# Giving each core one request group: six cores for the prompt's rows, two for the sample's

**Profiler page.** How to read it: one execution, slowest core, us unless ns; L and a number is a source line. 1 busy time by engine, 2 the same in 40 slices (tenths; PEclk the granted TensorE clock), 3 DMA queues, 4 the chain that set the end, 5 groups by cost and what they waited for, 6 DMA issues and landing times.

```text
span 1024.5 us, 10594 instructions; the slowest of 8 cores (999.9 to 1024.5 us)
## 1 busy us (share of the span) xinstructions
PE 863.0 (84%) x4215; PEld 427.2 (42%) x4215; DVE 276.5 (27%) x624; ACT 232.9 (23%) x445; POOL 39.5 (4%) x79
## 2 busy tenths in 40 slices
PE   6889999999999999999999977766667667666665
PEld 6866555675454555555653422222222222211111
DVE  5827314231355232232223321111111111100001
ACT  6514323343312222222111112111111111100000
POOL 1100010240000000000200000000000000000000
PEclk9998888888999999999999999999999999999998
DMA  8999769998989999999999999999999999999994
GB/s 256 329 333 322 232 213 284 317 302 243 282 274 328 318 304 316 304 322 316 329 335 342 339 324 337 346 333 339 344 345 337 344 340 335 343 334 337 344 338 156
DMA packets 48522, 320.56 MB, mean 313 GB/s; under 512 B 5905, under 2 KB 6368, under 8 KB 11864
## 3 DMA queue, kind: packets, MB, share of 16 engines
q1 hardware_dynamic: 46312, 312.63, 92.1%
q0 software_dynamic: 2160, 7.25, 2.3%
HBM read 316.36 MB, written 3.49 MB: 312 GB/s over the span
## 4 chain that ended last, share of the span: by engine, by line
PE 52%; DMA 42%; DVE 3%; SPq 1%; ACT 1%; issue 1%; DVEq 0%; ACTq 0%
PE bank L640 49%; DMA w_raw<-in_w_pairs 30%; DMA w_raw_more<-in_w_pairs 6%; DMA w_raw_late<-in_w_pairs 4%; PE bank L643 2%; DMA w_raw<-in_w 2%; DVE w_lo L1241 1%; SPq L601 1%; DVE score L1479 0%; ACT w_hi L990 0%; SPq L590 0%; DVE score L1491 0%; DVE h_tokens L1580 0%; DVE top L1489 0%; SPq L606 0%
## 5 line engine op out<-in xcount | busy, mean ns | idle before, releaser
L640 PE MATMUL bank<-w_raw,x_own_gained 128*44 128x512 f32 x672 | 166.4, 630 | 0.0
L640 PE MATMUL bank<-w_raw,h_gained 128*44 128x512 f32 x432 | 104.8, 605 | 48.7 <-DMA w_raw<-in_w_pairs 48.6
L1241 DVE TENSOR_TENSOR w_lo<-w_raw,w_hi 128x1024 fp32r<-128x1024 f32 (+1 forms) x74 | 88.1, 1196 | 95.4 <-ACT w_hi L990 94.5
L990 ACT CAST w_hi<-w_raw 128x1024 fp32r<-128x1024 f32 (+1 forms) x74 | 74.3, 1013 | 59.4 <-DMA w_raw<-in_w 31.6
L640 PE MATMUL bank<-w_hi,x_hi 128*128 128x512 f32 (+2 forms) x192 | 76.3, 398 | 5.1 <-DVE w_lo L1241 4.8
L640 PE MATMUL bank<-w_raw,y_product 128*42 128x512 f32 x224 | 53.7, 599 | 29.3 <-DMA w_raw<-in_w_pairs 29.3
L1397 DVE SCALAR_TENSOR_TENSOR conv<-u,conv_cols,conv 128x42 f32<-128x42 f32 x88 | 17.2, 258 | 225.9 <-ACTq L1111 225.9
L640 PEld LDWEIGHTS bank<-w_raw,h_gained 128*44 128x44 f32 x432 | 23.9, 120 | 118.8 <-DMA w_raw<-in_w_pairs 57.3
L640 PEld LDWEIGHTS bank<-w_raw,x_own_gained 128*44 128x44 f32 x672 | 39.1, 123 | 79.7 <-issue 75.6
L640 PE MATMUL bank<-w_hi,x_lo 128*128 128x512 f32 (+2 forms) x192 | 71.5, 372 | 0.0
L640 PE MATMUL bank<-w_lo,x_hi 128*128 128x512 f32 (+2 forms) x188 | 69.9, 372 | 0.0
(11 more groups left out here) (329 smaller groups left out, 1071.1 us busy)
## 6 DMA issues: line engine op xcount, KB each, us to landing
w_raw<-in_w_pairs SPq DMA_DIRECT2D x222, 1024.0 KB, 12.9
w_raw_more<-in_w_pairs SPq DMA_DIRECT2D x34, 1024.0 KB, 19.6
w_raw_late<-in_w_pairs SPq DMA_DIRECT2D x26, 1024.0 KB, 21.3
w_raw<-in_w SPq DMA_DIRECT2D x15, 512.0 KB, 16.1
w_raw<-in_w SPq DMA_DIRECT2D x8, 344.0 KB, 13.5
x_raw<-in_xT SPq DMA_DIRECT2D x2, 1024.0 KB, 13.8
mem_raw<-in_memT SPq DMA_DIRECT2D x3, 512.0 KB, 11.0
mem_kT<-in_cache_mem_kT POOLq DMA_DIRECT2D x1, 1024.0 KB, 12.4
```

The lines of the kernel that those rows point to most:

```text
L640: return pe.matmul(out, lhsT, rhs, start=first, stop=last)
L990: act.copy(whi[:, n % NH, 0:FLOATS[u]], raw_of(u)).then_inc(s.w_hi, 1)
L1241: dve.tensor_tensor(lo_of(u), raw_of(u), f32(whi[:, n % NH, 0:FLOATS[u]]), ALU.subtract).then_inc(s.w_lo, 1)
```

**Starting point.**

| | before |
|---|---|
| timed, median of 3 | 1012.99 us |
| profiled execution, span of the slowest core (core 7) | 1024.5 us |
| spans of all cores in it | 999.9 to 1024.5 us |
| TensorE matmul busy | 863.0 us (84%) |
| VectorE busy / ScalarE busy / GpSimd busy | 276.5 / 232.9 / 39.5 us |
| bytes moved, mean rate | 320.56 MB, 313 GB/s |
| chain of waits, by engine | PE 52%, DMA 42%, DVE 3% |

**Computes.**

```python
def mixer(x, pos, past, mstate, mem_k, mem_v, topk, g_mix, w_in, ...):
    xn = rmsnorm(x, g_mix)
    (mq, mk, mv, mo, mi, mf, aq, ak, av, iq, ik, iw, cq, gt) = split_in(xn @ w_in)
    # A: matrix memory over all earlier tokens: mk, mv, gates mi, mf
    # B: sparse attention: indexer picks topk keys among past + ak of all tokens
    # C: cross-attention of cq into 256 memory tokens (mem_k, mem_v)
    merged = jnp.sum(gates * proj, axis=2)
    return merged @ w_out, (k_new, v_new, ki_new), new_mstate

mkv = rmsnorm(mem_prompt, g_mem) @ w_mem_kv           # memory keys/values of the prompt
a, ... = mixer(xp, pos_p, None, zero_state, mk_p, mv_p, topk_p, *lw)              # prompt, 256 rows
a, ... = mixer(xs, pos_s, past, mstate, cache_mem_k, cache_mem_v, topk_s, *lw)    # sample, 64 rows
# then, for each group: h = x + a; h + conv_ffn(rmsnorm(h)); final rmsnorm
```

**Modification.** Cores 0 to 5 each take 43 prompt rows, cores 6 and 7 each take 43 sample rows (the last core of a group overlaps its neighbour), with 2 halo rows: 45 rows instead of 44. All cores run one program on other data. The context is 256 tokens wide on all: the prompt's, or the sample's padded with zero rows; the third tile is gone. Keys for the sparse attention are 256 cached and 256 new (before 256 + 256 + 64). Memory keys and values are the projection plus the cached ones: on prompt cores the cache is zero, on sample cores the memory tokens are zero; the sum costs two more VectorE operations for the keys and is part of the scaling for the values. Each of cores 0 to 3 stores a quarter of the memory keys and values, where before each core stored all. The ring of weight buffers has 16 places instead of 12, and the second ring, over the tokens' space, 8 instead of 10.

```diff
-T = TP + TS
+T = TP
-RP, RS = TP // CORES + HALO, TS // CORES + HALO
-R = RP + RS
+PROMPT_CORES = 6
+RF = 43
+R = RF + HALO
-KEYS = TP + PAST + TS
-TILES = ((0, P), (P, P), (2 * P, T - 2 * P))
+KEYS = PAST + T
+TILES = ((0, P), (P, P))
-NR, NH = 12, 5
+NR, NH = 16, 5
-NX, NA = 10, 4
+NX, NA = 8, 4
...
     for n in range(CG):
-        if n:
-            end = max(end, job("mem_v", n - 1).last)
+        end = max(end, job("mem_v", n).last)
...
-                    if j.kind == "ctx":
-
-                        mm(row_block(j), xs[:, kt_, :], h, kt_ == 0, False)
-                        last = mm(row_block(j), xs[:, kt_, :], l, False, kt_ == j.nk - 1)
...
-                    last.then_inc(s.sample_lo, 1)
-                    return
...
+                if j.kind == "mem_v":
+
+                    for t in range(2):
+                        c = slice(j.i * NC, j.i * NC + NC)
+                        last = dve.scalar_tensor_tensor(vm[:, t, c], G[j.banks[t]][:, :], vm_[:, 2, t:t + 1], vc[:, t, c], ALU.mult, ALU.add)
+                    last.then_inc(s.mem_v_out, 1)
+                    return
...
+                new.then_inc(s.mem_k_new, 1)
+                dve.wait_ge(s.mem_k_new, j.i + 1)
+                four = slice(4 * j.i, 4 * j.i + 4)
+                dve.tensor_tensor(kmT[:, four, :], kmT[:, four, :], kc[:, four, :], ALU.add).then_inc(s.mem_k_out, 1)
...
+                    pool.dma_start(o["mem_k"], kmT[:, :, 0:MSTORE]).then_inc(s.out_mem, 16)
+                    pool.dma_start(o["mem_v"], vm[0:MSTORE, 0, :]).then_inc(s.out_mem, 16)
...
+def own_first(core):
+    if is_sample(core):
+        return (core - PROMPT_CORES) * (TS - RF)
+    return min(core * RF, TP - RF)
```

More of the change, by code:

```diff
@@ L81, in __init__ @@
         self.length = nk // self.tiles
-        self.width = {"own": 1, "mem_k": 2, "mem_v": 2, "ctx": 3}[kind]
+        self.width = {"own": 1, "mem_k": 2, "mem_v": 2, "ctx": 2}[kind]
         self.units = []
@@ L183, in places @@
     last, a_used = job("mv", 1).units, job("out", 3).last
-    x_used = [last[n] for n in (1, 3, 5, 7, 1, 3, 5, 7, 3, 7)]
-    until = [NU] * NR + [job("down").last] * 3 + [NU] * 2 + [job("out").first - 1] * (NX - 5) + [NU] * NA
+    x_used = [last[n] for n in (1, 3, 5, 7, 1, 3, 5, 7)]
+    until = [NU] * NR + [job("down").last] * 3 + [NU] + [job("out").first - 1] * (NX - 4) + [NU] * NA
     held = [None] * NR + x_used + [a_used] * NA
@@ L188, in places @@
     slot, before, times = {}, {}, {}
-    pairs = ([(n, n + 1) for n in range(0, NR, 2)] + [(NR, NR + 1), (NR + 3, NR + 4), (NR + 5, NR + 6), (NR + 7, NR + 8)]
-             + [(n, n + 1) for n in range(NR + NX, NR + NX + NA, 2)])
+    pairs = [(n, n + 1) for n in range(0, NR + NX + NA, 2)]
     for u in range(NU):
@@ L298, in schedule @@
     u = wide_chain(u, [(1, ("row_cols", 0)), (2, ("own_rows", 0)), (2, ("decays", 0))])
-    for t in range(4):
+    for t in range(2):
         put(u + 1 + t, ("decay_add", t))
+    for t in range(3):
         put(u + 2 + t, ("decay_exp", t))
-    u += 6
+    u += 5
     u = wide_chain(max(u, job("mk", 1).last + 2), [(1, ("k_turn", h), ("k_turn", h + 1)) for h in range(0, MH, 2)])
-    u = wide_chain(max(u, turn_at[job("mq", 1)] + 1), [(1, ("a_scores", n)) for n in range(3)])
+    u = wide_chain(max(u, turn_at[job("mq", 1)] + 1), [(1, ("a_scores", n)) for n in range(2)])
     u = chain(u + 2, [[("k_weights", 0)]], 1)
@@ L470, in layer @@
         over = Region(r.off, REST)
-        Dp, qi = over("decays", [3, MH, R2]), over("q_inter", [MH, R])
-        DEi, cs = over("decays_inter", [MH, R2]), over("C_state_T", [MH, P + 1])
+        Dp, qi = over("decays", [2, MH, R1]), over("q_inter", [MH, R])
+        DEi, cs = over("decays_inter", [MH, R1]), over("C_state_T", [MH, P + 1])
         SD = Dp[:, :, :, 0:R]
@@ L551, in lo_of, with row_block, token_rows @@
             return part_of(u, wlo, wlo_x, wlo_a)
-        C_HEADS_OF, C_STEP = (range(4), (0, 1), (2, 3)), (32, 64, 64)
-        C_ROWS = (3 * 32 + RS, 64 + RP, 64 + RP)
         def c_parts(n):
[L558 to L567, removed]
+            in_ = M[1][:, 2 * P:4 * P].rearrange("p (d e c) -> p e d c", d=2, e=2)[:, :, :, 0:R]
+            return bst[2][:, 4 * n:4 * n + 4, :].rearrange("p (e d) c -> p e d c", e=2), in_
+        def row_block(j, t):
             return G[j.banks[t]][:, 0:j.cols]
-        def token_rows(j, t, n):
-            in_ = row_block(j, t)[0:n, :]
+        def token_rows(j, t):
+            in_ = row_block(j, t)
             if j.name == "mv":
-                return vt[0:n, t, 4 * j.i:4 * j.i + 4, 0:P], heads(in_, 4)
-            return {"ak": ak, "av": av, "mk": kt}[j.name][0:n, t, j.i * NC:j.i * NC + j.cols], in_
+                return vt[:, t, 4 * j.i:4 * j.i + 4, 0:P], heads(in_, 4)
+            return {"ak": ak, "av": av, "mk": kt}[j.name][:, t, j.i * NC:j.i * NC + j.cols], in_
         def steps_of(eng_stages, t):
@@ L728, in sums @@
                     pe.wait_ge(s.c_done, CG)
-                    for t in range(3):
+                    for t in range(2):
                         last = mm(M[1][:, t:t + 1], xcsq[:, t * P:t * P + P], one)
@@ L766, in c_scores @@
                     pe.wait_ge(s.t_read, 2)
-                    pe.wait_ge(s.mem_cache_in, 32)
                     pe.wait_ge(s.inv, 3)
                 else:
-                    pe.wait_ge(s.mem_k_out, n)
                     pe.wait_ge(s.c_exp, n)
-                q, w = cqT[:, :, :].rearrange("p h t -> p (h t)"), C_STEP[n]
+                pe.wait_ge(s.mem_k_out, n + 1)
+                q = cqT[:, :, :].rearrange("p h t -> p (h t)")
                 for d in range(2):
[L774 to L778, removed]
+                    for e in range(2):
+                        h, cols = 2 * n + e, R if e else 64
+                        at = (2 * h + d) * R
+                        last = mm(M[0][64 * e:64 * e + cols, 0:NMEM], q[:, at:at + cols], kmT[:, 2 * h + d, :], d == 0, d == 1)
                 last.then_inc(s.c_scored, 1)
@@ L793, in c_values @@
                     pe.wait_ge(s.c_rows, n)
-                    pe.wait_ge(s.ctx_out, job("mem_v", n - 1).n + 1)
-                v, w = vm if n else vc, C_STEP[n]
+                pe.wait_ge(s.mem_v_out, n + 1)
                 for t in range(2):
-                    for e, h in enumerate(C_HEADS_OF[n]):
-                        cols = w if h < C_HEADS_OF[n][-1] else RP if n else RS
-                        last = mm(M[2][w * e:w * e + cols, 0:256], cpT[:, t, w * e:w * e + cols], v[:, t, h * 256:h * 256 + 256], t == 0, t == 1)
+                    for e in range(2):
+                        h, cols = 2 * n + e, R if e else 64
+                        last = mm(M[2][64 * e:64 * e + cols, 0:256], cpT[:, t, 64 * e:64 * e + cols], vm[:, t, h * 256:h * 256 + 256], t == 0, t == 1)
                 last.then_inc(s.c_valued, 1)
@@ L846, in index @@
                     q = slice(64 * e, 64 * e + 64)
-                    mm(M[e][0:H2, :], iqd[q, n, :], ikT[q, 0:NC])
-                for e in range(2):
-                    q = slice(64 * e, 64 * e + 64)
-                    if e:
-                        pe.wait_ge(s.logits_new, n + 1)
-                    mm(M[2][0:H2, e * CH:e * CH + CH], iqd[q, n, :], ikT[q, NC:KEYS]).then_inc(s.logits if e else s.logits_new, 1)
+                    last = mm(M[e][0:H2, :], iqd[q, n, :], ikT[q, :])
+                last.then_inc(s.logits, 1)
             def q_scores(g):
@@ L861, in q_scores @@
                 q = aqT[:, 2 * g:2 * g + 2, :].rearrange("p h t -> p (h t)")
-                mm(M[0][0:H2, :], q, akT[:, g // 2, 0:NC])
-                mm(M[1][0:H2, 0:CH], q, akT[:, g // 2, NC:KEYS]).then_inc(s.q_scored, 1)
+                mm(M[0][0:H2, :], q, akT[:, g // 2, :]).then_inc(s.q_scored, 1)
             def q_turn(g):
                 pe.wait_ge(s.q_prob, g + 1)
-                for t in range(5):
-                    n = P if t < 4 else CH
-                    last = turn_(M[2][0:n, t * H2:t * H2 + H2], qp[0:H2, t * P:t * P + n])
+                for t in range(4):
+                    last = turn_(M[2][:, t * H2:t * H2 + H2], qp[0:H2, t * P:t * P + P])
                 last.then_inc(s.q_turned, 1)
@@ L873, in q_values @@
                 pe.wait_ge(s.q_pT, g + 1)
-                pe.wait_ge(s.ctx_out, job("av").n + 1)
+                pe.wait_ge(s.ctx_out, job("av").n - 1)
                 c = slice(g // 2 * P, g // 2 * P + P)
-                v = [av[:, t, :] for t in range(2)] + [vcache[:, t, :] for t in range(2)] + [av[0:CH, 2, :]]
-                for t in range(5):
-                    n = P if t < 4 else CH
-                    last = mm(M[1][:, 0:H2], v[t][:, c], qpT[0:n, t, :], t == 0, t == 4)
+                v = [vcache[:, t, :] for t in range(2)] + [av[:, t, :] for t in range(2)]
+                for t in range(4):
+                    last = mm(M[1][:, 0:H2], v[t][:, c], qpT[:, t, :], t == 0, t == 3)
                 last.then_inc(s.q_valued, 1)
@@ L904, in decays @@
```

(121 more changed lines are left out.)

314 lines of the change are left out of this document (122 added, 192 removed).

**Effect.** Change in run time: -3.3%.

The changed kernel takes 982.85 us, the median of 4 runs (977.34 to 987.17), against 1013.1 us: ratio 0.9673, 95% interval 0.9603 to 0.9743. That is 30 us less. Measured again on another chip beside 7 runs of the kernel before, it took 977.76 us against 1021.2 us, ratio 0.963 (0.9526 to 0.9734).

A forecast was written before the change was run, and what follows sets the result against it. The prediction took TensorE to bound the kernel until about 512 us and the loads, at about 339 GB/s, after it. From 1013 us it took 43 us of gain and gave back 10 us for imperfect overlap: 980 us, range 966 to 996 us.

The forecast's parts named there:

- 43 us of TensorE work: From 205 to 512 us: sample tile matmuls and shorter small work removed, about 43 us of TensorE out of 307 us.
- imperfect overlap: From 205 to 512 us: own units alternate with dense ones, so about 10 us is taken off the gain.
- What bounds the stretch before the change: Until about 512 us TensorE is busy at nine tenths or more in every slice, while loads run below their rate.
- That the loads are the next limit, at 339 GB/s: From 205 to 512 us: loads at 339 GB/s would take 264 us, TensorE about 260 us; possible gain 43 us.
- No cost of the new eviction: Memory stage, before 205 us: the added VectorE sums are a few microseconds beside an engine with room.
- the rival way to a slower kernel: Memory stage: values' eviction on VectorE and later cross-attention delay weight splits and stall TensorE; about 1020 us, slower: 0.04.
- 39 us of TensorE work for the sample tile: Context projections from about 205 us: 128 wide matmuls removed, 29 us, and 64 narrower ones, about 10 us.
- 4 us for the small work: From 205 to 512 us: shorter transposes, scores and state products give some 4 us more of TensorE.
- Before 205 us nothing large changes: Before 205 us: the memory projection stays and added VectorE sums are a few microseconds, so nothing large changes.
- the larger ring and the missing stores: From 205 to 512 us: four more ring buffers (2 MB) loaded ahead and about 1.5 MB of memory stores gone.
- The rate before the change, 303 GB/s from 205 to 512 us: In the twelve slices from 205 to 512 us the loads moved on average 303 GB/s, 93 MB.

**Why the time came near the forecast, and which steps of it failed.**

The forecast was 980 us. It took 43 us of TensorE work out of the stretch from 205 to 512 us, which TensorE bounded, found that the loads could follow by 43 us too, and took 10 us off for imperfect overlap. Measured: 982.85 us against 1013.1 us. The mechanism holds; the time fits because terms of the sum cancel.

**What bounds the stretch before the change: held.** The forecast took TensorE as the limit up to 512 us. With 168 of the sample tile's 192 matmuls left out of the kernel before, and nothing else changed, it took 1004.5 us against 1022.9 us on the same chip, 18 us less. From 205 to 512 us its loads then ran at 333 GB/s instead of 313, and TensorE's share of the chain of waits in that stretch went from 91% to 67%.

**That the loads are the next limit, at 339 GB/s: held.** From 205 to 512 us the rate rose from 313 to 337 GB/s and the DMA share from 0.94 to 1.00; the chain of waits went from 52% TensorE and 42% loads to 33% and 60%. This is why 34 us of matmuls brought only 18 us.

**No cost of the new eviction: held.** The added sums of the memory keys and values on VectorE were the rival way to a slower kernel. TensorE waits 0.6 us, once, for the memory values after the change, and 10.0 us instead of 7.2 us, once, for the split of the memory weights (core 0).

**39 us of TensorE work for the sample tile: held.** From start to start the tile's 192 matmuls took 39.1 us in the kernel before; 192 of the same widths put back into the changed kernel took 38.2 us there. In busy time they show as 30 us only.

**4 us for the small work: too small by a factor of four.** The small work (scores, transposes and states of 64 more keys, one round of cross-attention less) is 147 matmuls and 16 us from start to start, 0.11 us each. The forecast had looked at no row for this term. All that left TensorE is thus 55 us, not 43 (in busy time 52 us on one core, 842.2 to 790.1 us). The sum did not feel it much, since the loads set the new time of the stretch.

**"Before 205 us nothing large changes": failed.** The loads moved 314 instead of 302 GB/s up to 205 us (mean of six cores), 2.5 MB or 7 us at 340 GB/s, a quarter of what was gained by rate. The forecast had put the larger ring and the missing stores into the sum, but into the stretch after 205 us. With the ring back at 12 places (beside the matmuls), the rate up to 205 us fell from 316 to 305 GB/s and the time rose by 10 us, against 6 us forecast for 2 MB; with every core storing all memory keys and values again it rose by another 6 to 7 us, against 4.4 us.

**The rate before the change, 303 GB/s from 205 to 512 us: read from a slowed core.** The row it came from is that of core 7 in an execution in which that core's clock was 0.81 to 0.83 between 100 and 250 us, and it took 1024.5 us. Cores 0 to 5 of the same execution, whose clock was not lowered, moved 313 GB/s. The difference is 3 MB, or 9 us. The forecast counted these 9 us as room for the loads and took them off a base of 1013 us, though that time comes from executions 11 us shorter than the profiled one.

**10 us for imperfect overlap: not there.** The loads ran at 337 of the assumed 339 GB/s, with a DMA share of 1.00; what is missing is 2 us. So these 10 us took back the 9 us that the slowed core had put in too much. That the forecast lies 3 us from the measured time is luck to this extent.

**The main cause, then.** From 205 to 512 us TensorE was the limit and the loads waited for it. The change took work from TensorE, the sample tile's 39 us above all, until the loads became the limit: leaving out 168 of the tile's matmuls alone brings the loads there from 313 to 333 GB/s and the kernel 18 us, while the whole change brings 337 GB/s. The rest of the gain is on the side of the loads, mostly before 205 us: four more places in the ring of weight buffers, and 2.4 MB fewer bytes. Of the 39 us between the two kernels measured side by side on one chip (973.2 and 1012.0 us), the sample tile's matmuls account for 9 us when put back alone, the ring for 10 us more, the stores for 6 to 7 us more, and the rest for 13 us. The same matmuls are worth more from the other end, since there nothing else had been taken from TensorE. That the small work carries most of the last 13 us is argued from its 16 us of TensorE time and was not isolated; 0.8 MB fewer bytes (2.4 us) and a second ring with two places fewer are in that step too.

The Trainium skill, "Perfetto Trace Analysis", section Identifying the Most-Contended Engine, warns that TensorE's busy share is no good measure of how close it runs to its roofline, since pipelined matmuls look smaller in the trace. The rows agree: 38 us of matmuls put back raised the busy time by 30 us. And from 205 to 512 us core 2's TensorE is busy 300.97 us before and 287.25 us after, 98% and 94%, while the limit changed hands; the DMA share, 0.94 and 1.00, showed it.

**What to carry to other kernels.**

Where two limits take turns, sum what a change does to each and for each stretch, and expect a part to be worth more when it is done alone than when it is taken from the finished kernel: 168 of the matmuls were worth 18 us when left out of the kernel before, and 192 of them 9 us when put back into the finished kernel. Before adding up a forecast, see that its rates and its base time come from cores in the same state of the clock: one slowed core was worth 9 us here. Places for loads to run ahead can be worth more than their bytes once: four places of 512 KB, 6 us of load time, were worth 10 us here, most of it before 205 us. Price matmuls by the distance of starts and not by busy time, small ones by their count and not by their columns, and stores by the moment in which they fall.

**What was not expected of the hardware.**

- Small matmuls are hardly cheaper than some of the large ones: 147 of them, most of 64 columns or rows, took 16 us from start to start, 0.11 us each. Of the context's matmuls those of 256 columns took 0.12 us each, those of 344 columns 0.16 us and those of 512 columns 0.23 us.
- Busy time hides a part of added work: 192 matmuls that TensorE needed 38 us for, from start to start, raised its busy time by 30 us (793.6 to 824.0 us).
- Two chips differ by 1%: the kernel with the matmuls back took 991.9 us on one and 982.4 us on the other, with the kernel before at 1022.9 and 1012.0 us. The ratios of the two kernels agree within 0.1% (0.9697 and 0.9708), so a kernel is compared only with what ran on its own chip.
